# Expert loop: gate-up weights in two loads in place of four, down weights with neighbouring rows in one partition

### Which function is being tuned?

```python
gates = einsum('tk,tke->te', w, one_hot(eidx, N_EXPERTS))      # 8 of 64 experts per token
def chunk(args):
    tc, gc = args
    g, u = split(einsum('td,edf->tef', tc, w_gu), 2, axis=-1)  # w_gu:   64 x 1024 x 512
    return einsum('tef,efd->td', silu(g) * u * gc[..., None], w_down)  # w_down: 64 x 256 x 1024
```

### Which lines change?

The gate-up weights of the three single lanes go out in 2 loads of 4 chunks (1 MiB, 8 KiB in a row in each partition) in place of 4 loads of 2 chunks (512 KiB, 4 KiB in a row). There are two semaphores for "read" and two for "in" in place of four, so the matmuls wait at chunk 0 and at chunk 4, and a buffer is given back in halves. In the down weights, partition p holds rows 2p and 2p+1 (8 KiB in a row) in place of rows p and 128+p (twice 4 KiB); to match, the transposes take the even and the odd columns of the hidden values. This holds for all four lanes.

```diff
-        PIECE_C = DC // 4
-        gu_read = [sem(f"step_gu_read{x}") for x in range(3)] + [gu_full]
-        gu_in = [sem(f"expert_gu_in{x}") for x in range(4)]
+        PIECES = 2
+        PIECE_C = DC // PIECES
+        gu_read = [sem(f"step_gu_read{x}") for x in range(PIECES - 1)] + [gu_full]
+        gu_in = [sem(f"expert_gu_in{x}") for x in range(PIECES)]
...
-                for part in range(4):
+                for part in range(PIECES):
                     wait(gu_in[part], lanes_in(i))
                     for c in range(PIECE_C * part, PIECE_C * (part + 1)):
...
                 for j in range(2):
-                    ins = tr(ps[4 + half][:, j * P:(j + 1) * P], hid[:, j * P:(j + 1) * P],
-                             ident[:])
+                    ins = tr(ps[4 + half][:, j * P:(j + 1) * P],
+                             hid.rearrange("p (q f) -> p f q", f=2)[:, j, :], ident[:])
...
-            dn = A["w_exp_down_2"].rearrange("l e (f p) n -> (l e) p f n", p=P)
+            dn = A["w_exp_down_2"].rearrange("l e (p f) n -> (l e) p f n", p=P)
...
-            for k in range(4):
+            for k in range(PIECES):
                 piece(0, here[0], k)
...
             for i in range(1, STEPS):
                 more = i + 1 < STEPS
-                for k in range(4):
+                for k in range(PIECES):
                     wait(gu_read[k], i)
                     for g in singles:
                         x, new = here[g]
                         piece(g, x, k, cond=new)
```

### What does the profiler show before the change?

How to read it: one execution, slowest core, us unless ns; L and a number is a source line. 1 busy time by engine, 2 the same in 40 slices (tenths; PEclk the granted TensorE clock), 3 DMA queues, 4 the chain that set the end, 5 groups by cost and what they waited for, 6 DMA issues and landing times.

```text
span 1528.9 us, 28176 instructions
## 1 busy us (share of the span) xinstructions
PE 1483.6 (97%) x10916; PEld 1049.5 (69%) x10916; DVE 750.8 (49%) x1257; ACT 560.6 (37%) x917; POOL 133.4 (9%) x116
## 2 busy tenths in 40 slices
PE   8999999998999999999999999999999999999997
PEld 8999978758598799998897855674434444444442
DVE  5555447355573755554699967672121222221223
ACT  5333353053252543333646575132222222222221
POOL 3200010100000000000387400000000000000000
PEclk9999999999999999999999999999999999999999
DMA  9945385231354496544855532569999977987995
GB/s 326 316 167 190 140 281 178 83 111 57 104 186 142 138 305 206 202 137 165 293 204 171 189 115 89 192 255 381 373 412 408 377 276 296 381 312 298 400 362 212
DMA packets 153932, 360.40 MB, mean 236 GB/s; under 512 B 12160, under 2 KB 59472, under 8 KB 147281
## 3 DMA queue, kind: packets, MB, share of 16 engines
q1 hardware_dynamic: 150176, 352.48, 63.3%
q0 software_dynamic: 1792, 3.09, 0.7%
q10 hardware_dynamic: 1840, 3.17, 0.6%
HBM read 583.04 MB, written 2.16 MB: 383 GB/s over the span
## 4 chain that ended last, share of the span: by engine, by line
PE 85%; DVE 5%; ACT 4%; DMA 3%; issue 1%; SPq 1%; ACTq 0%; DVEq 0%
PE bank L703 15%; PE bank L3163 13%; PE bank L662 8%; PE bank L3191 7%; PE bank L2264 6%; PE bank L1114 5%; PE bank L3092 4%; PE bank L3072 4%; PE bank L1851 3%; PE bank L1868 3%; PE bank L2249 2%; PE bank L1123 2%; PE bank L1382 2%; DMA ring<-in_w_exp_down 2%; PE bank L683 2%; ACT arena L2796 1%
## 5 line engine op out<-in xcount | busy, mean ns | idle before, releaser
L776 DVE TENSOR_TENSOR w_low<-ring,w_high 128x2048 fp32r<-128x2048 f32 x60 | 137.4, 2292 | 78.0 <-ACT w_high L741 77.8
L741 ACT ACTIVATE w_high<-ring 128x2048 fp32r<-128x2048 f32 x60 | 114.6, 1913 | 64.2 <-PE bank L662 59.2
L3191 PE MATMUL bank<-ring,arena 128*32 128x512 f32 x768 | 119.1, 606 | 5.6 <-DMA ring<-in_w_exp_down 5.6
L3191 PE MATMUL bank<-arena 128*32 128x512 f32 x256 | 118.4, 606 | 0.0
L3163 PE MATMUL bank<-ring,xT 128*32 128x512 f32 x768 | 113.4, 592 | 1.8 <-DMA ring<-in_w_exp_gu 1.8
L3163 PE MATMUL bank<-ring,xn 128*32 128x512 f32 x768 | 112.8, 592 | 1.3 <-DVE xn L3384 1.3
L3163 PE MATMUL bank<-arena,xT 128*32 128x512 f32 x256 | 113.1, 593 | 0.0
L3163 PE MATMUL bank<-arena,xn 128*32 128x512 f32 x256 | 112.5, 592 | 0.0
L3390 DVE SCALAR_TENSOR_TENSOR arena<-bank,arena 128x256 f32<-128x256 f32 x32 | 15.5, 484 | 195.8 <-ACT arena L3462 195.8
L2489 DVE SCALAR_TENSOR_TENSOR bank<-arena,sm,bank 128x256 f32<-128x256 f32 x232 | 91.0, 480 | 0.0
L2182 POOL TENSOR_TENSOR ring_low<-ring,ring_tail 128x2048 fp32r<-128x2048 f32 x19 | 87.6, 4627 | 31.0 <-ACT ring_tail L610 31.0
(11 more groups left out here) (638 smaller groups left out, 3105.0 us busy)
## 6 DMA issues: line engine op xcount, KB each, us to landing
ring<-in_w_exp_gu SPq DMA_DIRECT2D x256, 512.0 KB
ring<-in_w_exp_down SPq DMA_DIRECT2D x97, 1024.0 KB, 9.1
ring<-in_w_exp_gu SPq DMA_DIRECT2D x66, 1024.0 KB, 6.0
arena<-in_w_exp_gu SPq DMA_DIRECT2D x128, 512.0 KB
arena<-in_w_exp_down SPq DMA_DIRECT2D x32, 1024.0 KB
ring<-in_w_in SPq DMA_DIRECT2D x42, 768.0 KB, 6.1
ring<-in_ffn_w_gate SPq DMA_DIRECT2D x21, 1024.0 KB, 7.3
ring<-in_ffn_w_up SPq DMA_DIRECT2D x21, 1024.0 KB, 9.6
```

What stands on the lines that cost most here:

```text
L741: ac.eng.activation(high[:], raw_piece(s, p), ACT.Copy).then_inc(high_set[p], 1)
L776: v.eng.tensor_tensor(low[:], raw_piece((base + a) % NS, p), high[:].bitcast(F32), ALU.subtract).then_inc(low_set[p], 1)
L3191: ins = mm(ps[6 + n][r, :], hidT[:, j, r], down_of(g, i)[:, j, n * 512:(n + 1) * 512], start=j == 0, stop=j == 1, skip_group_check=True)
```

### How fast was the old version?

| | before |
|---|---|
| median time | 1528.08 us |
| span of the profiled execution | 1528.9 us |
| TensorE busy | 1483.6 us (97%) |
| expert loop, first gate-up matmul to last scatter | 1040.3 to 1519 us |
| a usual step of the loop | 14.74 us: gate-up 6.87, down 3.46, gather, scatter, transposes and owners the rest |
| TensorE idle for a gate-up or down load, 1040 to 1525 us | 7.4 us |
| DMA share of the loop, 20 us stretches | 0.48 to 1.03, 184 to 418 GB/s |

### What was predicted before the run?

TensorE was taken to set the expert loop's pace, loads only in bursts, with a floor of 1516.5 us. Catching up, matmuls behind the last load and late start (-5 + 1.7 + 0.6, about -2.5 us) gave 1525.5 us, range 1519 to 1533.

### What happened to the run time?

Slower: a run takes 0.57% more time than it did.

The changed kernel is slower: 1541.24 us (median of five runs, 1536.27 to 1544.34) beside 1529.4 us for the kernel before (five runs, 1527.65 to 1533.34). The ratio is 1.0057, with a 95% interval of 1.0039 to 1.0074; 0.57% of 1529.4 is 8.7 us. The range given, 1519 to 1533 us, does not hold it.

A forecast was written before the change was run, and what follows sets the result against it.

The forecast's parts named there:

- the first two old losses: Expert loop before 1136 and 1217 us: 6.1 us lost to late loads, 5 us caught up, 1.7 us more where gate-up comes last.
- the third: Loss of 5.4 us before 1385 us in the expert loop, after a stretch at DMA share 0.68; grows about 0.6 us net.
- the strided transposes: Transposes of even and odd hidden columns in the expert loop: taken as free.
- The catching up of 5 us: First two losses in the loop: 4% more rate over about 130 us with the DMA full wins back 5 us.
- 4% more rate: Expert weight loads with 8 KiB in a row: 432 GB/s seen, against 396 and near 405 with 4 KiB rows.
- The late start: A step's first load leaves after 3.4 us of gate-up matmuls, not 1.7; costs 1.7 us where the queue had run empty.
- More matmuls behind the last load: Where gate-up weights come last, 3.4 us of matmuls instead of 1.7 remain behind the last load: 1.7 us more.
- The strongest way to the slow side: No rate from 8 KiB rows; bursts from an empty queue start 1.7 us late, three places and two or three steps: 1536 us.

### Why was the prediction wrong?

**The cause.** The loss comes from the coarser gate-up loads, in two ways, each shown alone in the otherwise unchanged kernel. With four loads that only started as late as in the changed kernel (after half of the gate-up matmuls, not after a quarter) the ratio was 1.0046 (1.0031 to 1.0061), and the stage (from the shared expert's down product, just before the loop, to the last step) 7.0 us longer. With four loads that TensorE only waited for in halves it was 1.0034 (1.0018 to 1.0050), and 5.7 us. With both it was 1.0119, and 14.6 us. Two loads with longer rows in place of four give a good part of that back: the two loads alone, with the old down layout, stand at 1.0034 (1.0020 to 1.0048), the full change at 1.0057 (1.0039 to 1.0074). Part of each loss is a lower granted clock behind the waits; an estimate from the clocks of all runs is 4 of the 8.7 us.

**Where the sum failed.** "Old losses" are the three places in the loop where the kernel before already lost time to late loads. The prediction's terms (their sum is -2.7, which it rounds to -2.5) beside what the profile of the changed kernel shows against the profile before, in us:

| | predicted | measured |
|---|---|---|
| the first two old losses (before 1136 and 1217 us) | -5 + 1.7 | +1.6 |
| the third (before 1385 us) | +0.6 | -1.0 |
| the entrance of the loop, up to step 1 | 0 | +3.7 |
| steps that had lost nothing, and the last step | 0 | +2.5 |
| the strided transposes | 0 | +0.9 |
| all | -2.7 | +7.7 |

**The catching up of 5 us did not come. That is the largest fault.** The prediction took 4% more rate, let it add up over 130 us with the DMA full, and set all of it against the first two losses (6.2 us). In the changed kernel these two are 7.8 us. The rate rose less: between 1100 and 1140 us, with the queue full, the kernel before moved 409 GB/s and the changed one 424 and 418 (421, so 2.9%), and over all full 20 us stretches of the loop 411 and 419, 2%; with the gate-up part alone it was 418 and 414 in the first two, 1.7%. The 4% came from comparing 432 with 396 and about 405 GB/s in stretches of 5 us. The Trainium skill, "DMA: Bandwidth & Descriptors", section "Why small descriptors are slow (HBM only)", has a fixed cost of about 3 cycles for each packet, at 32 bytes a cycle; an estimate from that page for rows of 8 KiB instead of 4 KiB is 2 x 131 / 259, or 1.2%. The trace agrees with the direction and measures more, 2 to 2.9%; the measurement decides. And more rate did not become less waiting: with the down rows alone at 8 KiB, and nothing started later, TensorE waited 7.3 us for loads where it had waited 7.4. Where many steps wait, the form of the loads was worth more: to a kernel with both costs, which waits for loads in 16 of its steps, two loads of 8 KiB rows gave back 8.8 us by the profiles (13 by the times).

**The entrance of the loop was left out of the sum.** The prediction looked at three places inside the loop where the chain of waits ran through a load, and treated the start as unchanged. Before the loop's first matmul the kernel before had waited 1.3 us, for VectorE and not for a load; the chain doesn't show that the last lane's first quarter had landed only 0.7 us before that matmul, at 1039.55 us, and its second quarter only after it. With halves, TensorE stood 3.3 us for this lane's first load, the granted clock was 0.80 and 0.77 in the two stretches of 4 us there, the first gate-up products took 8.77 us where they had taken 7.07, and the stage lost 3.7 us by step 1. When the first step's loads alone were put back into quarters, the ratio fell from 1.0057 to 1.0017 (1.0004 to 1.0030), and the 3.7 us to 0.6.

**The late start was priced at 0.6 us net, at one of the three old losses.** The prediction took it that a start 1.7 us later costs 1.7 us only where the queue had run empty and a loss followed at once, and that there it was mostly paid for by the rate. The mechanism was right, the size wrong. Alone, the late start costs 7.0 us: it made all three old losses longer, by 2.0 us before 1136 us, 1.4 before 1217 and 2.1 before 1385 (36.94 us for two steps, where two usual ones take 29.49, so 7.45 lost in place of 5.4; 1.7 of the growth is a second fall of the clock), made losses of 0.4 us each at 1192 and 1431 us in steps that had just been in time, and 0.8 us more in the last step. DMA time left idle in a quiet stretch (share 0.79 where it was 0.92, 1070 to 1085 us) is owed by the next burst, even if TensorE waits for nothing in between.

**More matmuls behind the last load: 1.7 us, at one place.** The term itself was right: behind the load that ended at 1141 us 3.64 us of matmuls remained, where it had been 1.92, and that loss grew from 2.6 to 3.9 us. But the coarse wait alone costs 5.7 us. It turned arrivals that had been just in time into waits: six steps that had lost nothing lost 0.4 to 1.5 us each there, 4.4 us in all. The changed kernel has such waits for the loads at 1298, 1421 and 1508 us (0.3, 0.1 and 1.0 us). The prediction counted old losses only and no near misses.

**The strided transpose was taken as free. It was nearly so.** It costs 0.03 us a step, 1 us in all, and the down layout as a whole is at 1.0000 (0.9987 to 1.0013).

**The strongest way to the slow side** was given as 1536 us, from "8 KiB rows bring no rate and bursts start late". The late bursts were its right half. The missing half was not the rate, which came in part, but the coarse arrival and the entrance.

**What stays open.** The full change (1.0057) lies 0.23% above its gate-up part (1.0034) though the down part alone costs nothing; the intervals overlap, and no run tells chance from an interaction there. Whether the longer rows or the smaller number of loads gave back the 8.8 us was not separated. And of the 6.2 us that the quartered first loads gave back by the profiles, only 3.1 lie in the entrance. Of the other 3.1, 1.7 are one fall of the clock less, behind a wait that was no shorter (2.2 us, where it had been 2.0); what makes the clock fall behind one wait and not behind another, these runs don't show. The DMA was idle for about 2 us less of 1048 to 1056 us, which later bursts need not make up; that this accounts for what is left was not shown. A finer release under whole 1 MiB loads was not tried.

### What carries over to other kernels?

A load into a single buffer has two edges: its size says how long the queue must wait to start it, and how much must have landed before the reader may go on. Halving the number of loads moves both the wrong way, and the longer rows have to pay for it; here, where the queue is only sometimes full, they did not. Before merging loads, look for the places where data was just in time, not only for those where it was late, above all at the entrance of the loop, and keep the first loads small even when later ones are large.

### What was new of the hardware?

- After a wait of TensorE the granted clock fell to 0.50 in some cases and stayed at 1.00 in others, and the wait's length alone did not decide it. It fell after waits of 1.8 us (kernel before, 1217 us) and 2.0 us (changed kernel, 1226 us), and stayed after 2.0 us (new down layout alone, 1219 us), 2.2 and even 2.9 us (first loads in quarters, 1223 and 1134 us). At the loop's entrance it fell after waits of 2.6, 2.6 and 3.3 us and stayed after 1.3 to 1.8 us. The 64 matmuls behind the 3.3 us wait took 8.77 us in place of 7.07, so a fall cost 1.7 us. The slow matmuls in the loop are 1061 ns at most where the usual ones are 592, and no granted clock but 0.50 and 1.00 occurs in the eight traces: the two levels of 1.2 and 2.4 GHz. The Trainium skill, "TensorE: Matmul & The Clock Gate", section "What's actually happening", says that there are only these two and that activity releases the throttle; the trace agrees with that, the clock came back to 1.00 while the matmuls ran on.
- One core alone drew 409 to 424 GB/s of weights from HBM over 20 us stretches, with all 16 DMA engines full. With 8 KiB rows throughout, and gate-up loads of 1 MiB in place of 512 KiB, that rate was 2 to 2.9% higher.
- A transpose on TensorE that reads every second float32 column takes 283 ns instead of 273, its weight load 204 instead of 140.
